# Dilated attention with its far keys gathered by rest of 4, in score blocks of 64 by 32, and a rearranged head

### Which function is being tuned?

```python
DILATED_BRANCHES = ((128, 1), (512, 4), (2048, 16))      # window, dilation
def _dilated_attention(q, k, v):
    # query t attends to t, t-d, t-2d, ..., t-window (causal), for each branch
    outs = [_dilated_branch(qh, kh, vh, w, d) for (w, d) in DILATED_BRANCHES]
    m_all = jnp.maximum(jnp.maximum(outs[0][0], outs[1][0]), outs[2][0])
    num = sum(jnp.exp(m - m_all)[..., None] * acc for (m, l, acc) in outs)
    den = sum(jnp.exp(m - m_all) * l for (m, l, acc) in outs)
    return num / den[..., None]

# first block
h = rms_norm(x, norm_in)
proj = h @ w_in
```

### Which lines change?

Far keys (beyond the block itself and the one before) are taken only where their index has the same rest by 4 as the query. Queries of a block are laid out by that rest when they are copied out of PSUM, 32 of each. A unit then has 8 score matmuls (4 rests, 2 heads) of 64 by 32 over the near 256 keys and 8 over n = 32(i-1) far keys of each rest, read with a stride of 4. The keys of a unit are 128 for i = 0 and 256 + n otherwise, at most 448, and the transposes follow. The values of the far keys are needed with the keys of each rest on partitions: the value rows are stored to DRAM and loaded in that order (VP, two tiles), and each block of far keys has 8 value matmuls of 32 columns. The output is put back in the order of the tokens. At the head the norm row is loaded on one partition and spread by a matmul with ones, a fourth raw buffer takes the fourth weight unit, and the order of the head's loads and splits changes.

```diff
--- before.py
+++ after.py
@@ -167,7 +167,10 @@
-    dist = (q[:, None] + 896) - np.arange(1024)[None, :]
+    u, r, col = (q % 32)[:, None], (q // 32)[:, None], np.arange(448)[None, :]
+    dist = np.where(col < 192, 4 * u - 4 * col + 896, 128 + 4 * u + r - (col - 192))
...

@@ -226,8 +229,8 @@
-        self.slots, self.raw_n, self.may_grow = 6, 3, True
-        self.slot_user, self.raw_user, self.held = [None] * 6, [None] * 3, [False] * 6
+        self.slots, self.raw_n, self.may_grow = 6, 4, True
+        self.slot_user, self.raw_user, self.held = [None] * 6, [None] * 4, [False] * 6
         self.at, self.upto, self.loaded, self.extra, self.extra_raw, self.extra_place = {}, {}, 0, {}, {}, []
     def pump(self, anchor, force=False, times=1):

@@ -388,7 +391,7 @@
-        w_raw = [signal(f"w_raw{i}", 16) for i in range(3)]
+        w_raw = [signal(f"w_raw{i}", 16) for i in range(4)]
         w_hi, w_lo, w_used = signal("w_hi"), signal("w_lo"), signal("w_used")

@@ -457,6 +460,7 @@
+        rowd = nc.dram_tensor("rows_kept", [1024, 512], F32, kind="Internal").ap()
...

@@ -472,11 +476,11 @@
-        W = Weights([RAWS[:, 1024 * j:1024 * j + 1024] for j in range(3)], WR, [RR[:, 4096 + 2048 * j:6144 + 2048 * j] for j in range(2)],
+        W = Weights([RAWS[:, 1024 * j:1024 * j + 1024] for j in range(3)] + [R[:, 11264:12288]], WR, [RR[:, 4096 + 2048 * j:6144 + 2048 * j] for j in range(2)],
...
-            W.slab(w_in, c0)
+            W.slab(w_in, c0, raws=3 if c0 else 4)
...

@@ -520,13 +524,14 @@
-        def pe_tokens_steps(pe, key, n, t, us, waits, last, emptied):
+        def pe_tokens_steps(pe, key, n, t, us, waits, last, emptied, later=()):
...
-                pe.wait_ge(*w_lo[u])
+                wait_all(pe, [w_lo[u]] + (list(later) if j == 2 else []))
...

@@ -543,8 +548,8 @@
-        def pe_tokens(pe, key, n, t, us, waits, last, emptied):
-            for _ in pe_tokens_steps(pe, key, n, t, us, waits, last, emptied):
+        def pe_tokens(pe, key, n, t, us, waits, last, emptied, later=()):
+            for _ in pe_tokens_steps(pe, key, n, t, us, waits, last, emptied, later):
                 pass
             W.pump(key, times=4 if last else 1)

@@ -648,12 +653,25 @@
+        def far_keys(i):
+            return 32 * (i - 1) if i else 0
+        def blocks(name, s):
+            i = unit(name, s)[0]
+            if name != "dil":
+                return [128 * j for j in range(i + 1)]
+            n = far_keys(i)
+            return [n + 128 * j for j in range(min(i + 1, 2))] + list(range(0, n, 128))
         def keys_of(name, s):
-            return 128 * (unit(name, s)[0] + 1)
+            i = unit(name, s)[0]
+            return far_keys(i) + min(256, 128 * (i + 1)) if name == "dil" else 128 * (i + 1)
         def groups(name, s):
-            n = unit(name, s)[0] + 1
+            n = len(blocks(name, s))
             return [(j0, min(4, n - j0)) for j0 in range(0, n, 4)]
         def pieces(N):

@@ -693,10 +711,10 @@
-                    for k, (m_, n0, n1, l_, r_, start, stop) in enumerate(parts):
+                    for k, (m_, n0, rows, cols, l_, r_, start, stop) in enumerate(parts):
                         b = score_bank(s, m_, N, n0)
                         wait_all(pe, free[b])
-                        mk = pe.mm(Bk[b][:, 0:n1 - n0], l_, r_, start, stop)
+                        mk = pe.mm(Bk[b][rows, cols], l_, r_, start, stop)
...

@@ -716,11 +734,13 @@
+                        at_col = blocks(name, q)
...
-                                mk = pe.tr(Bk[b][:, 128 * j:128 * j + 128], slot(name, q, m_)[:, (j0 + j) * 128:(j0 + j + 1) * 128], ident)
+                                x = at_col[j0 + j]
+                                mk = pe.tr(Bk[b][:, 128 * j:128 * j + 128], slot(name, q, m_)[:, x:x + 128], ident)
...

@@ -803,6 +823,7 @@
+        ones_row = R[0:1, 15104:15232]
...

@@ -855,7 +876,9 @@
-                   "dil": [TR[:, 1024 * j:1024 * j + 1024] for j in range(8)]}
+                   "dil": [TR[:, 512 * j:512 * j + 512] for j in range(8)]}
+        VP = [TR[0:n, o:o + 2048].rearrange("p (r d) -> p r d", r=4) for n, o in ((128, 4096), (64, 6144))]
...

@@ -926,14 +949,20 @@
+            wait_all(pe, [load["norm_in"], table["ones"]])
+            for k in range(2):
+                m = pe.mm(Bk[4 + k], ones_row, n_in_row[0:1, 512 * k:512 * k + 512], True, True)
+            m.then_inc(*mm_done("norm_in"))
+            free[4] = free[5] = [table["norm_in"]]
             parts(("h", 0), x_scaled[0], 8, [scaled["h", 0]])
-            for j in range(3):
+            for j in range(4):
...
-                pe_tokens(pe, ("q", t), 512, t, us, [t_lo["h", t, 4]], t == 7, rot_sin["q", t])
+                pe_tokens(pe, ("q", t), 512, t, us, [t_lo["h", t, 0]], t == 7, rot_sin["q", t], [t_lo["h", t, 4]])
...

@@ -952,8 +981,8 @@
-                return [(m_, n0, n1, left[64 * m_:64 * m_ + 64, g, 128 * i:128 * i + 128], right[64 * m_:64 * m_ + 64, g, n0:n1], True, True)
-                        for n0, n1 in pieces(N) for m_ in range(2)]
+                return [(m_, n0, slice(0, 128), slice(0, n1 - n0), left[64 * m_:64 * m_ + 64, g, 128 * i:128 * i + 128],
+                         right[64 * m_:64 * m_ + 64, g, n0:n1], True, True) for n0, n1 in pieces(N) for m_ in range(2)]
             def values_diff(b, q, i, h):
                 wait_all(pe, [p_done("diff", q, 0, j0) for j0, _ in groups("diff", q)])

@@ -1139,21 +1168,43 @@
+            def scores_dil(i, g, N):
+                n, near = far_keys(i), 128 * max(i - 1, 0)
+                half_ = lambda x, m_: x[64 * m_:64 * m_ + 64, g, :]
+                rows = lambda r: slice(32 * r, 32 * r + 32)
+                left = lambda r, m_: half_(qT2, m_)[:, 128 * i + 32 * r:128 * i + 32 * r + 32]
+                quarters = [(r, m_) for r in range(4) for m_ in range(2)]
+                parts = [(m_, 0, rows(r), slice(n, N), left(r, m_), half_(kT2, m_)[:, near:128 * i + 128], True, True) for r, m_ in quarters]
+                if n:
+                    parts += [(m_, 0, rows(r), slice(0, n), left(r, m_), half_(kT2, m_)[:, r:4 * n:4], True, True) for r, m_ in quarters]
+                return parts
             def values_dil(b, q, i, g):
                 wait_all(pe, [p_done("dil", q, m_, j0) for m_ in range(2) for j0, _ in groups("dil", q)])
-                for j in range(i + 1):
+                near = min(i + 1, 2)
+                far = [(f, min(128, far_keys(i) - 128 * f)) for f in range(len(blocks("dil", q)) - near)]
+                for j in range(near):
                     for m_ in range(2):
                         h = 2 * g + m_
-                        pe.mm(Bk[b][64 * m_:64 * m_ + 64, 0:128], V2[:, j, 64 * h:64 * h + 64],
-                              p_turned("dil", q, m_)[:, 128 * j:128 * j + 128], j == 0, j == i)
+                        pe.mm(Bk[b][64 * m_:64 * m_ + 64, 0:128], V2[:, i + 1 - near + j, 64 * h:64 * h + 64],
+                              p_turned("dil", q, m_)[:, 128 * j:128 * j + 128], j == 0, j == near - 1 and not far)
+                for f, n in far:
+                    pe.wait_ge(*load["vp", f])
+                    for r in range(4):
+                        for m_ in range(2):
+                            h = 2 * g + m_
+                            pe.mm(Bk[b][64 * m_:64 * m_ + 64, 32 * r:32 * r + 32], VP[f][0:n, r, 64 * h:64 * h + 64],
+                                  p_turned("dil", q, m_)[0:n, 128 * (near + f) + 32 * r:128 * (near + f) + 32 * r + 32], False,
+                                  f == len(far) - 1 and r == 3)
...
-            pe_attention(pe, "dil", lambda i, g, N: two_halves(qT2, kT2, i, g, N), values_dil,
+            pe_attention(pe, "dil", scores_dil, values_dil,
                          [out_act["k2", 3, 1], out_act["v2", 7]])
             W.may_grow = False

@@ -1546,10 +1597,12 @@
-            for t in range(2):
-                act_mean_sq(act, ("h", t), xr[:, t, :], [load["x", t]])
+            act_mean_sq(act, ("h", 0), xr[:, 0, :], [load["x", 0]])
+            W.hi(act, ("start", 0))
             act_parts(act, ("h", 0), 8, 0)
-            for j in range(3):
+            W.hi(act, ("start", 1))
+            act_mean_sq(act, ("h", 1), xr[:, 1, :], [load["x", 1]])
+            for j in (2, 3):
...

@@ -1710,7 +1763,9 @@
-                    act.act(qT2[:, c, halves[s_]], Bk[at("q2", c, s_)], ACT.Copy, scale=-0.125).then_inc(*out_act("q2", c, s_))
+                    act.act(qT2[:, c, halves[s_]].rearrange("p (i r u) -> p i r u", i=4, r=4),
+                            Bk[at("q2", c, s_)].rearrange("p (i u r) -> p i r u", i=4, r=4), ACT.Copy, scale=-0.125).then_inc(*out_act("q2", c, s_))
...

@@ -1992,13 +2047,18 @@
-                wait_all(dve, [load["norm_in"]] + ([tr_done["h", t - 2, 4]] if t > 1 else []))
+                wait_all(dve, [table["norm_in"]] + ([tr_done["h", t - 2, 4]] if t > 1 else []))
```

(42 more changed lines are left out.)

### What does the profiler show before the change?

How to read it: one execution, slowest core, us unless ns; L and a number is a source line. 1 busy time by engine, 2 the same in 40 slices (tenths; PEclk the granted TensorE clock), 3 DMA queues, 4 the chain that set the end, 5 groups by cost and what they waited for, 6 DMA issues and landing times.

```text
span 2573.1 us, 40153 instructions
## 1 busy us (share of the span) xinstructions
PE 2433.1 (95%) x17336; PEld 1920.8 (75%) x17336; DVE 1031.8 (40%) x1812; ACT 804.9 (31%) x1487; POOL 283.6 (11%) x307
## 2 busy tenths in 40 slices
PE   7899989999999999898899999989899999999998
PEld 6777668987466468786677878877678888888886
DVE  6224542121143225304534544664733434344444
ACT  4124442222232213315534534442522122221212
POOL 1200002120101110000000010220311000000003
PEclk9999999999999999999989999999999999999999
DMA  4110111123001332300011130002411111111103
GB/s 159 33 49 29 54 50 66 55 69 116 22 1 64 133 115 82 81 24 1 1 36 66 33 116 13 17 24 96 134 58 50 49 50 49 50 49 45 54 25 131
DMA packets 112960, 151.10 MB, mean 59 GB/s; under 512 B 13808, under 2 KB 74352, under 8 KB 112656
## 3 DMA queue, kind: packets, MB, share of 16 engines
q1 hardware_dynamic: 105488, 121.79, 14.9%
q0 software_dynamic: 7296, 26.74, 2.7%
HBM read 121.25 MB, written 27.26 MB: 58 GB/s over the span
## 4 chain that ended last, share of the span: by engine, by line
PE 86%; DVE 5%; ACT 3%; issue 2%; DMA 2%; POOL 1%; SPq 0%; DVEq 0%; ACTq 0%; POOLq 0%
PE PS L101 81%; PE PS L104 5%; DVE R L71 1%; DVE Wr L63 1%; ACT Wr L97 1%; DVE W L63 1%; DMA RAWS<-w_in 1%; ACT W L97 1%; DVE Ar L63 0%; ACT PS L98 0%; DMA C<-c_invf 0%; ACT C L97 0%; DVE R L63 0%; DVE A L63 0%; POOL R L63 0%
## 5 line engine op out<-in xcount | busy, mean ns | idle before, releaser
L101 PE MATMUL PS<-Wr,Ar 128*128 128x512 f32 (+2 forms) x2976 | 700.6, 392 | 8.2 <-DVE Wr L63 4.4
L101 PEld LDWEIGHTS PS<-Wr,Ar 128*128 128x128 f32 x2976 | 551.3, 192 | 125.6 <-ACT C L97 9.5
L101 PE MATMUL PS<-Ar,Wr 128*128 128x512 f32 (+1 forms) x2592 | 609.6, 396 | 3.6 <-DVE Ar L63 3.6
L101 PEld LDWEIGHTS PS<-Ar,Wr 128*128 128x128 f32 (+1 forms) x2592 | 493.7, 191 | 109.9 <-DVE Ar L63 3.8
L101 PE MATMUL PS<-Wr,Rr 128*128 128x512 f32 x1536 | 350.6, 389 | 0.0
L63 DVE TENSOR_TENSOR Wr<-RAWS,Wr 128x1024 fp32r<-128x1024 f32 (+2 forms) x148 | 176.9, 1204 | 407.6 <-ACT Wr L97 406.2
L101 PEld LDWEIGHTS PS<-Wr,Rr 128*128 128x128 f32 x1536 | 288.3, 188 | 59.9
L97 ACT ACTIVATE Wr<-RAWS 128x1024 fp32r<-128x1024 f32 (+2 forms) x148 | 152.1, 1038 | 413.8 <-PE PS L101 347.4
L63 DVE TENSOR_TENSOR R<-PS,R 128x512 f32<-128x512 f32 x240 | 160.9, 689 | 135.5 <-PE PS L101 135.5
L97 ACT ACTIVATE R<-PS 128x512 f32<-128x512 f32 (+3 forms) x128 | 69.9, 556 | 392.2 <-PE PS L101 221.0
L101 PE MATMUL PS<-W,R 128*64 128x128 f32 (+2 forms) x1088 | 168.0, 342 | 7.2 <-DVE W L82 5.1
(11 more groups left out here) (133 smaller groups left out, 2013.3 us busy)
## 6 DMA issues: line engine op xcount, KB each, us to landing
RAWS<-w_in SPq DMA_DIRECT2D x36, 512.0 KB, 4.5
RAWS<-w_ffn_up SPq DMA_DIRECT2D x32, 512.0 KB, 4.1
RAWS<-w_ffn_down SPq DMA_DIRECT2D x32, 512.0 KB, 3.5
RAWS<-w_in_first SPq DMA_DIRECT2D x25, 512.0 KB, 4.0
weights_kept<-C POOLq DMA_DIRECT2D x32, 256.0 KB, 2.3
RAWS<-w_out SPq DMA_DIRECT2D x16, 512.0 KB, 5.4
C<-weights_kept SPq DMA_DIRECT2D x32, 256.0 KB, 2.6
x_kept<-R POOLq DMA_DIRECT2D x16, 512.0 KB, 2.9
```

The lines of the kernel that those rows point to most:

```text
L101: return self.e.matmul(out, l, r, start=start, stop=stop) if self.e else self.none
```

### What were the times without the change?

| | before |
|---|---|
| time, median of 3 runs | 2575.45 us (2575.31 to 2576.91) |
| time of the profiled execution | 2574.85 us |
| span of its profile | 2573.1 us |
| TensorE busy | 2433.1 us (95%) |
| VectorE, ScalarE, GpSimd busy | 1031.8, 804.9, 283.6 us |
| mean granted TensorE clock | 0.973 |
| chain that ended last | PE 86%, DVE 5%, ACT 3%, issue 2%, DMA 2% |

### What did the forecast say?

TensorE was taken to bound the dilated attention, and the head from the second token block on. Attention -22 us and head -5 us sum to -27 us, giving 2548 us, range 2533 to 2566 (faster 0.90, same 0.03, slower 0.07).

### What happened to the run time?

Faster: a run takes 0.97% less time than it did.

| | before | changed |
|---|---|---|
| time, median | 2576.18 us (2575.31 to 2581.36) | 2553.27 us (2548.55 to 2557.01) |
| ratio | | 0.9903 (95% interval 0.9885 to 0.9921) |
| time of the profiled execution | 2574.85 us | 2557.01 us |
| span of its profile | 2573.1 us | 2555.2 us |
| the attention stage, first score matmul to the next projection | 142.6 us | 115.0 us |

The time fell by 22.9 us of medians, inside the stated range; by the interval of the ratio it is 20 to 30 us. The changed kernel's profiled execution is the slowest of its four, so the two profiles differ by less (17.9 us) than the medians do.

What follows compares the result with a forecast made beforehand.

Steps and rivals of the forecast that it cites:

- the stated range: Whole kernel: predicted time 2548 us, range 2533 to 2566 us.
- That TensorE bounds the stage, and that it shrinks with the keys: Dilated attention, 142.7 us for 32 units: TensorE has little idle; fewer keys, at most 448, give -22 us.
- my figures per unit for the last four query blocks: Transposes and bank wait: about 1.3 to 1.5 us less a unit in the last two blocks, 1.1 to 1.4 before.
- That the 64 by 32 score tiles run side by side: Attention scores: with all eight tiles side by side, about 1.0 us a unit, 0.2 to 1.0 less in last four blocks.
- the slower case I named: Attention scores: the four 32-column tiles do not overlap, 2 to 3 us a unit, +35 us, 2583 us; slower given 0.07.
- That far values return part of what the scores save: Attention values: 16 more records a block of far keys, 40 to 60 ns each, 0.6 to 1.0 us a block.
- a loss of 0.3 to 0.6 us a unit: Attention units with few far keys: far values return about this much; about even at the end.
- That the head gives 5 us: Head: TensorE's 3.74 us idle and VectorE's 1.71 us wait go, the second token block starts about 5 us earlier, -5 us.

### Why was the prediction right, and what was wrong in its terms?

The main cause of the gain is the shorter key range of the dilated attention, at most 448 keys instead of 1024. It shortens the attention stage from 142.6 to 115.0 us. With the attention change alone the kernel ran 28 us faster (ratio 0.9892, interval 0.9872 to 0.9911). With the head change alone it did not move (1.0003, 0.9991 to 1.0015).

1. **That TensorE bounds the stage, and that it shrinks with the keys: right, with a total put too low.** I forecast 22 us. The stage went from 142.6 to 115.0 us, 27.6 us less. Transposes gave 14.1 us (40.0 to 25.9) and the waits on the bank copies between them 9.0 us, together 23.1; my figures per unit for the last four query blocks add up to 19 to 23 us. Scores gave 10.3 us (40.0 to 29.7), where mine add up to 3 to 16. With some 4 us taken off for the values, the middles of these terms come to about 27 us. The terms were well sized; the 22 us that I took for their sum was too low. One group of at most four transposed blocks a map, instead of two groups, was worth more than the cheaper scores.

2. **That the 64 by 32 score tiles run side by side: right.** In the last block's units scores took 1.34 us where I had put about 1.0, and 1.99 before. With all of them forced into one column group, which leaves three quarters of the scores out, they took 4.63 us, and the stage 177.4 us. That is the slower case I named, larger than its 35 us: about 62 us over the changed stage. The Trainium skill, "TensorE: Matmul & The Clock Gate", Part 3 on packing small matmuls, has matmuls at different tile positions run concurrently. By that rule, the traces agree for this shape: four column groups cut the time to 0.29 of one group's (1.34 against 4.63 us).

3. **That far values return part of what the scores save: right in the first blocks with far keys, too high in all.** Their 512 records took 17.3 us, 34 ns each, against the 40 to 60 ns I had scaled from matmuls that load twice as many weight columns. I had counted a loss of 0.3 to 0.6 us a unit where few keys lie far. Blocks 2 and 3 lost 0.48 and 0.25 us a unit, blocks 4 and 5 gained 0.22 and 0.43, and values as a whole are even, 33.3 and 33.0 us.

4. **Missed: what the new load pushes back in the queue.** I counted the values' load as free, since its data are not needed until the first unit with far keys. The data were in time. But the queue waits for the end of the keys' projection before it issues that load, and a weight load for a later projection stood behind it. VectorE's program reaches that weight's split before the second unit's row maximum, and the fourth unit's scores need the banks which that row maximum empties, so TensorE idled 8.18 us instead of 2.16. With that weight load put ahead of the values' load, the stage took 109.0 us and the kernel 2543.87 us, ratio 0.9865 to the kernel before. Without this miss the stage's gain is 33.6 us.

5. **That the head gives 5 us: wrong.** I had taken it that the second block of tokens would start earlier once two gaps were gone. The gap of 3.74 us before the fourth weight unit did go. The wait of 1.71 us for the norm row did not: it was replaced by a longer way. Two matmuls spread the row (four records, 3.78 us) and a copy takes 1.23 us, so VectorE's first scale began at 10.38 us instead of 8.99; it began between 9.84 and 10.38 us in all five profiles with the new head, and at 8.99 and 7.20 us in the two with the old one.

   The failed step is that block 1 would start earlier without the gap. In TensorE's program the transposes of block 2 stand ahead of block 1's matmuls. Their scaled tokens come from VectorE behind the rotation tables, and these now run at 20.60 us instead of 19.38, as the spread norm row and four weight splits stand before them. So the scale of block 2 ends at 29.74 us against 29.46 before. With that scale moved ahead of the tables, block 1 began at 27.20 instead of 31.42 us. A gap that is removed in front of another that ends at the same time gives nothing.

   The slower clock behind a gap was there before and after. In the changed kernel TensorE idled 2.82 us, and the granted clock was 0.52 from 29.8 to 33.0 us, about the lower of its two levels (1.2 GHz), and 1.00 after. In the kernel before it idled 3.74 us, and the clock was 0.56 from 26.7 to 29.5 us. So 24 matmuls took 6.39 us in the one and six took 2.71 us in the other, where 24 take 5.7 us at the full clock.

The sum came out near, -22.9 us measured for -27 forecast, because errors of both signs cancelled: without the queue's miss the stage saves 33.6 us rather than 22, the queue gave back 6.0, and the head gave nothing rather than 5. That the total fits this well is in part luck.

Between the two profiles only 17.9 us of the stage's 27.6 are left. The stage begins 2.5 us later (1178.62 against 1176.14 us), and from its end to the end of the kernel it takes 1261.6 us against 1254.3. No run ties this to the change: the other kernels with the new attention took 1261.0, 1258.1, 1254.6 and 1254.1 us there, and the one with the old attention and the new head 1258.1. These are single executions, and the two with the old attention lie within the spread of the others.

### What carries over to other kernels?

When a change adds a load with a wait in front of it, list every load behind it in that queue and which engine's program order depends on each: the data of the new load can be in time while an unrelated load behind it stalls the bounding engine. Count transposes and bank waits as well as matmuls when a key range shrinks; here they were the larger part. Before a gap is booked as a gain, look up what the next matmul in program order waits for.

### What did the runs show of the hardware that was not expected?

Sixteen fp32 matmul records (eight matmuls) of 64 by 32 weights and 256 columns took 0.66 us over eight tile positions and 1.92 us over two that share one column group. In the kernel before, eight records of 64 by 128 weights and 512 columns, the same number of columns in all, took 1.99 us; so near columns cost as little in one narrow column group as there.

With sixteen more records of 192 far columns it was 1.34 against 4.63 us, 3.5 times for a quarter of the column groups. The far records thus cost 0.68 and 2.71 us: per column 1.4 times the near ones in four column groups, and 1.9 times in one. The near keys are read in order and the far keys with a stride of four. No run here shows whether the stride is the cause. A kernel with far keys copied so that they lie in order would tell, and the far scores are where time may still be left.

Two fp32 matmuls of one row by 512 columns, TensorE's first work, spanned 3.78 us, more than the load of the full spread row had cost VectorE in waiting (1.71 us).

The landing of the first loads moved the start of block 1 by 2.2 us between two executions of the same head code (30.81 and 28.61 us).
